# Routing on x with the norm's gain in the routing weights, the mean taken by halves, the first expert slab behind the first gather piece, and unread matmuls in TensorE's waits

**Trace summary.** One profiled execution on the slowest core, in us unless ns is written; L12 is line 12 of the kernel. 1 busy time (PEld: TensorE's weight loads), 2 busy tenths in 40 slices (PEclk: granted clock), 3 DMA queues, 4 the chain that ended last, 5 costly groups with the idle time before them and its releaser, 6 DMA issues. The chain is left out here.

```text
span 2012.9 us, 21154 instructions
## 1 busy us (share of the span) xinstructions
PE 1710.6 (85%) x9170; PEld 1124.7 (56%) x9170; DVE 546.0 (27%) x1111; ACT 341.6 (17%) x729; POOL 0.2 (0%) x4
## 2 busy tenths in 40 slices
PE   8999976666666999998566766599999999999999
PEld 7788522122222878874122312177888878888744
DVE  4853210010000675421000100036473333210000
ACT  2241200000000413211000000012341434110000
POOL 0000000000000000000000000000000000000000
PEclk9999898788888999999887988899999999999999
DMA  8446799999999734479999999973434332343441
GB/s 362 169 174 242 317 427 428 427 427 427 428 427 427 307 145 171 171 289 428 427 427 427 427 428 428 427 298 138 131 140 144 116 111 75 127 161 142 151 167 63
DMA packets 40464, 560.98 MB, mean 279 GB/s; under 512 B 4624, under 2 KB 4752, under 8 KB 5904
## 3 DMA queue, kind: packets, MB, share of 16 engines
q1 hardware_dynamic: 40368, 559.57, 68.6%
HBM read 558.50 MB, written 1.05 MB: 278 GB/s over the span
## 5 line engine op out<-in xcount | busy, mean ns | idle before, releaser
L1660 PE MATMUL ps<-late,ring 128*128 128x256 f32 (+1 forms) x1312 | 289.2, 382 | 0.6 <-DVE b_sc L2286 0.6
L1660 PEld LDWEIGHTS ps<-late,ring 128*128 128x128 f32 (+1 forms) x1312 | 246.5, 189 | 42.2 <-issue 4.6
L574 PE MATMUL ps<-late,ring 128*128 128x256 f32 x1088 | 239.5, 380 | 0.0
L1223 PE MATMUL ps<-ring,hB 128*32 128x512 f32 x1088 | 160.8, 720 | 91.3 <-DMA ring<-in_stream 91.3
L574 PEld LDWEIGHTS ps<-late,ring 128*128 128x128 f32 x1088 | 205.6, 190 | 31.1 <-issue 3.7
L1223 PE MATMUL ps<-l_extra,hB 128*32 128x512 f32 x800 | 115.4, 703 | 54.5 <-DMA l_extra<-in_stream 54.5
L1223 PEld LDWEIGHTS ps<-ring,hB 128*32 128x32 f32 x1088 | 35.2, 121 | 205.0 <-issue 128.3
L1235 PE MATMUL ps<-ring,l_work 128*32 128x512 f32 x608 | 79.8, 652 | 48.1 <-DMA ring<-in_stream 41.4
L1922 PE MATMUL ps<-ring 128*128 128x512 f32 x256 | 110.0, 592 | 0.0
L1333 DVE TENSOR_TENSOR l_work<-ps,l_work 128x512 f32<-128x512 f32 x16 | 11.1, 692 | 350.8 <-ACT l_work L1308 350.8
L990 DVE SCALAR_TENSOR_TENSOR l_extra<-l_extra,lpar 128x256 f32<-128x256 f32 x232 | 102.1, 481 | 3.6
(11 more groups left out here) (325 smaller groups left out, 1779.2 us busy)
## 6 DMA issues: line engine op xcount, KB each, us to landing
ring<-in_stream SPq DMA_DIRECT2D x166, 2048.0 KB, 38.6
l_extra<-in_stream SPq DMA_DIRECT2D x70, 2048.0 KB, 48.9
late<-in_stream SPq DMA_DIRECT2D x16, 2048.0 KB, 49.6
ring<-in_stream SPq DMA_DIRECT2D x6, 1792.0 KB, 13.9
ring<-in_stream SPq DMA_DIRECT2D x4, 1344.0 KB, 7.8
ring<-in_stream SPq DMA_DIRECT2D x2, 1764.0 KB, 9.6
ring<-in_stream SPq DMA_DIRECT2D x2, 1024.0 KB, 8.1
l_extra<-in_stream SPq DMA_DIRECT2D x2, 1024.0 KB, 49.2
```

What stands on the lines that cost most here:

```text
L574: mm = self.nc.tensor.matmul(out[:, m * T:(m + 1) * T], w[:, k, c * P:(c + 1) * P], src[:, k, :], start=(k == 0), stop=(k == kc - 1))
L1223: mm = nc.tensor.matmul(out[js, :], x_slots[:, c, js], w[:, 0, j * D + at:j * D + at + FF], start=(c == 0), stop=(c == DC - 1))
L1660: mm = nc.tensor.matmul(out[0:width, m * T:(m + 1) * T], w[:, k, (c0 + m) * width:(c0 + m + 1) * width], src[:, k, :], start=(k == 0), sto ...
```

**Old kernel.**

- time, median of 3 runs: 2009.08 us (2007.23 to 2013.55)
- profiled execution: 2015.02 us, span 2012.9 us
- TensorE matmuls busy: 1710.6 us (85%)
- VectorE busy: 546.0 us (27%)
- ScalarE busy: 341.6 us (17%)
- DMA: 560.98 MB, mean 279 GB/s
- mean granted TensorE clock: 0.936

**Computes.**

```python
def _hier_moe(h, w_rg, b_rg, w_re, b_re, w_gate, w_up, w_down):
    ...
    lg = (hf @ w_rg + b_rg).astype(jnp.float32)                 # 4 groups
    pg = jax.nn.softmax(lg, axis=-1)
    gsel = jnp.argmax(lg, axis=-1)
    le = (hf @ w_re + b_re).astype(jnp.float32).reshape(T, N_EXPERT_GROUPS, EXPERTS_PER_GROUP)
    le_sel = jnp.take_along_axis(le, gsel[:, None, None], axis=1)[:, 0]
    top_v, top_i = lax.top_k(le_sel, TOP_K_IN_GROUP)            # 2 of 8 experts
    gate = jnp.take_along_axis(pg, gsel[:, None], axis=1) * jax.nn.softmax(top_v, axis=-1)
    ...
        hb = jax.nn.silu(xb @ w_gate[e]) * (xb @ w_up[e])
        return hb @ w_down[e]
    ...

def first_block(x, p, ...):
    for i in range(DEPTH):                                      # DEPTH = 2
        h = _rms_norm(x, norm_mix[i])
        z = h @ w_in[i]
        ...                                                     # attention, convolution, gates
        merged = jax.nn.sigmoid(ga) * y_a + jax.nn.sigmoid(gb) * y_b
        x = x + merged @ w_out[i]
        h2 = _rms_norm(x, norm_ffn[i])
        x = x + _hier_moe(h2, w_route_group[i], b_route_group[i], w_route_expert[i],
                          b_route_expert[i], w_exp_gate[i], w_exp_up[i], w_exp_down[i])
        g_ple = jax.nn.sigmoid(_rms_norm(x, norm_ple[i]) @ w_ple_gate[i])
        x = x + g_ple * (p[i] @ w_ple_proj[i])
    return _rms_norm(x, norm_final)
```

**Change tried.** The routing weights are multiplied with the norm's gain on VectorE ahead of the last projection, and the routing matmuls read `xT` and not `hA`. The last `w_out` bank is added and squared in two halves; its two squares go straight into the mean, which now has a bank for each half of the tokens, and the other three banks are summed on VectorE as before. In a layer's first quad the second gather piece is put behind the first slab. Matmuls whose result nobody reads are put ahead of three waits of TensorE: twelve at the start of the program, four before the placement in each layer, and seven at the end of the last layer's block.

```diff
@@ Layers.__init__ @@
+        self.idle = self.put[0]
...
-                              ln_mean=(6,), ln_var=(7,), ..., route=(4, 5), mean_ffn=(6,),
+                              ln_mean=(6,), ln_var=(7,), ..., route=(4, 5), mean_ffn=(6, 7),
...
             pe.wait_ge(sem_ready, c + 1)
             mm = self.nc.tensor.matmul(out[:, 0:T], self.const[:, C_ONE:C_ONE + P], src[:, c, :], start=(c == 0), stop=(c == chunks_ - 1))
         mm.then_inc(self.filled[stage], 1)
+
+    def keep_busy(self, bank, moving, count):
+
+        for _ in range(count):
+            self.nc.tensor.matmul(bank[:, 0:T], moving[:, 0:P], moving, start=True, stop=True)
 
     def mean_square(self, pe, claim, name):
 
...
 
         self.nc.scalar.activation(self.sq[name][:, pair(b), :], self.xT[:, pair(b), :], ACT.Square).then_inc(self.squares[name], 1)
 
-    def sum_bank(self, dve, step, name, b):
+    def sum_bank(self, dve, step, name, b, last=3):
 
         dve.wait_ge(self.squares[name], b + 1)
         if b:
             step.settle()
             acc = flat(self.sq[name][:, 0:2, :])
             i = self.nc.vector.tensor_tensor(acc, acc, flat(self.sq[name][:, pair(b), :]), ALU.add)
-            if b == 3:
+            if b == last:
                 i.then_inc(self.sums[name], 1)
             else:
                 step(i)
...
 
         def route(ks):
             for k in ks:
-                pe.wait_ge(self.scaled["ffn"], k + 1)
+                if k == DC - 2:
+                    pe.wait_ge(self.x_half, 1)
+                else:
+                    pe.wait_ge(emptied["w_out"], k // 2 + 1)
                 for t in range(TT):
-                    mm = nc.tensor.matmul(routes[t][:, 0:ROUTES], self.hA[:, k, t * P:(t + 1) * P], route_w[:, k, :],
+                    mm = nc.tensor.matmul(routes[t][:, 0:ROUTES], self.xT[:, k, t * P:(t + 1) * P], route_w[:, k, :],
                                           start=(k == 0), stop=(k == DC - 1))
                     if k == DC - 1:
                         mm.then_inc(filled["route"], 1)
...
                     routes.extend(claim("route", t) for t in range(TT))
                     route(range(4))
             store.free(i, filled["w_out"], 2 * n + 2)
-        route(range(4, DC))
-        out = claim("mean_ffn", 0)
+        means = [claim("mean_ffn", t) for t in range(TT)]
+
+        def mean_ffn(cs):
+            for t in range(TT):
+                for c in cs:
+                    mm = nc.tensor.matmul(means[t][:, 0:1], self.sq["ffn"][:, c, t * P:(t + 1) * P], self.const[:, C_ONE:C_ONE + 1],
+                                          start=(c == 0), stop=(c == DC - 1))
+                if c == DC - 1:
+                    mm.then_inc(filled["mean_ffn"], 1)
+
+        route(range(4, DC - 2))
         pe.wait_ge(self.sums["ffn"], 1)
-        for t in range(TT):
-            for c in range(2):
-                mm = nc.tensor.matmul(out[:, t:t + 1], self.sq["ffn"][:, c, t * P:(t + 1) * P], self.const[:, C_ONE:C_ONE + 1],
-                                      start=(c == 0), stop=(c == 1))
-        mm.then_inc(filled["mean_ffn"], 1)
+        mean_ffn(range(2))
+        route(range(DC - 2, DC))
+        for c in (DC - 2, DC - 1):
+            pe.wait_ge(self.squares["ffn"], c - 2)
+            mean_ffn((c,))
 
         for b in range(4):
             out = claim("htok", b)
             t, h = b // 2, b % 2
             for c in range(4):
+                if t == 0:
+                    pe.wait_ge(self.scaled["ffn"], 4 * h + c + 1)
                 mm = nc.tensor.transpose(out[:, c * P:(c + 1) * P], self.hA[:, 4 * h + c, t * P:(t + 1) * P], ident)
             mm.then_inc(filled["htok"], 1)
 
         out = claim("place", 0)
+        self.keep_busy(out, self.const[:, C_UPTO:C_UPTO + T], 4)
         pe.wait_ge(self.mask_ready, 1)
         mask = self.gate_over
         upto, one = self.const[:, C_UPTO:C_UPTO + P], self.const[:, C_ONE:C_ONE + P]
...
             sc_act(self.conv[:, c, :], self.conv[:, c, :], ACT.Silu, bias=self.param(layer, "ln_conv_b", c),
                    scale=self.param(layer, "ln_conv_g", c)).then_inc(self.conv_act, 1)
         self.warm(step, ACT.Sqrt)
-        for b in range(4):
+        for b in range(3):
             act.wait_ge(emptied["w_out"], b + 1)
             self.square_bank("ffn", b)
-        act.wait_ge(filled["mean_ffn"], 1)
-        sc_act(self.small[:, 1, 0:TT], bank("mean_ffn")[:, 0:TT], ACT.Sqrt, bias=self.eps(), scale=1.0 / D).then_inc(emptied["mean_ffn"], 1)
+        for c in (DC - 2, DC - 1):
+            if c == DC - 2:
+                act.wait_ge(self.x_half, 1)
+            else:
+                act.wait_ge(emptied["w_out"], 4)
+            sc_act(self.sq["ffn"][:, c, :], self.xT[:, c, :], ACT.Square).then_inc(self.squares["ffn"], 1)
+        for t in range(TT):
+            act.wait_ge(filled["mean_ffn"], t + 1)
+            sc_act(self.small[:, 1, t:t + 1], bank("mean_ffn", t)[:, 0:1], ACT.Sqrt, bias=self.eps(), scale=1.0 / D).then_inc(emptied["mean_ffn"], 1)
         self.warm(step, ACT.Exp)
         act.wait_ge(self.lmax_ready, 1)
         for b in range(4):
...
             vec.tensor_tensor(flat(merged[:, pair(b), :]), flat(merged[:, pair(b), :]), raw[:, b % 2],
                               ALU.add).then_inc(emptied["y_b"], 1)
 
-        for b in range(4):
+        for c in range(DC):
+            at = layer * L_COLS + L_ROUTE + c * ROUTES
+            w = self.lpar[:, at:at + ROUTES]
+            step(vec.tensor_scalar(w, w, param(layer, "norm_ffn", c), None, ALU.mult))
+        for b in range(3):
             dve.wait_ge(filled["w_out"], b + 1)
             x = flat(xT[:, pair(b), :])
             vec.tensor_tensor(x, x, bank("w_out", b)[:], ALU.add).then_inc(emptied["w_out"], 1)
             dve.wait_ge(emptied["w_out"], b + 1)
             self.scale_by_gain(layer, "ffn", range(2 * b, 2 * b + 2))
-            self.sum_bank(dve, step, "ffn", b)
+            self.sum_bank(dve, step, "ffn", b, 2)
+        dve.wait_ge(filled["w_out"], 4)
+        for c, done in ((DC - 2, self.x_half), (DC - 1, emptied["w_out"])):
+            vec.tensor_tensor(xT[:, c, :], xT[:, c, :], bank("w_out", 3)[:, (c - DC + 2) * T:(c - DC + 3) * T], ALU.add).then_inc(done, 1)
+        dve.wait_ge(emptied["w_out"], 4)
+        self.scale_by_gain(layer, "ffn", range(DC - 2, DC))
         self.routing(dve, step, layer, n0)
 
     def routing(self, dve, step, layer, n0):
...
                 step(f(t))
             step.settle()
 
-        dve.wait_ge(emptied["mean_ffn"], 1)
-        step(vec.reciprocal(self.r_tok[:], self.small[:, 1, 0:TT]))
-        step.settle()
         bias = self.lpar[:, layer * L_COLS + L_BIAS:layer * L_COLS + L_COLS]
         for t in both:
+            dve.wait_ge(emptied["mean_ffn"], t + 1)
+            step(vec.reciprocal(self.r_tok[:, t:t + 1], self.small[:, 1, t:t + 1]))
+            step.settle()
             dve.wait_ge(filled["route"], t + 1)
             vec.scalar_tensor_tensor(logit[:, t], self.bank("route", t)[:, 0:ROUTES], self.r_tok[:, t:t + 1], bias, ALU.mult, ALU.add)\
                 .then_inc(emptied["route"], 1)
...
         if q0 == 0:
             pe.wait_ge(self.emptied["htok"], 4)
         gather(n0, 0)
-        gather(n0, 1)
         for q in range(q0, q1):
             n = n0 + q - q0
             if q > q0:
                 pe.wait_ge(self.hid_ready, n)
             for c in range(DC):
-                if q == q0 and c in (2, 4):
-                    gather(n, c // 2 + 1)
+                if q == q0 and c in (1, 2, 4):
+                    gather(n, {1: 1, 2: 2, 4: 3}[c])
                 if c % 2 == 0:
                     pe.wait_ge(self.x_copied, 4 * n + c // 2 + 1)
                 gate_up(q, n, c)
...
                 if c == 6 and q == q0:
                     turn_put(n)
             if q == 0:
-                pe.wait_ge(self.emptied["mean_ffn"], 1)
+                pe.wait_ge(self.emptied["mean_ffn"], TT)
                 pe.wait_ge(self.emptied["place"], 1)
             if q < q1 - 1:
                 if q > q0:
...
                     inputs.wait_p(pe, layer - 1)
                     self.moe_tensor(pe, layer - 1, SPLIT, QUADS, 0, claim)
                     self.ple_tensor(pe, claim, layer - 1)
+                    if not head:
+                        pe.wait_ge(self.emptied["ple_gate"], 2)
+                        self.keep_busy(self.ps[3], self.const[:, C_UPTO:C_UPTO + T], 7)
                 else:
+                    pe.wait_ge(self.idle_set, 1)
+                    self.keep_busy(self.ps[7], self.idle, 12)
                     inputs.wait(pe)
                 if head:
                     self.front_tensor(pe, claim, layer, inputs)
...
                     self.moe_vector(dve, SPLIT, QUADS, 0)
                     self.ple_vector(dve, step, layer - 1, head)
                 else:
+                    self.nc.vector.memset(self.idle, 0.0).then_inc(self.idle_set, 1)
                     inputs.wait(dve)
```

(6 more changed lines are left out.)

**Estimate beforehand.** The prediction took the weight stream to bind each MoE stage and TensorE's own chain the second block. It summed 2.7 + 1.5 + 2 + 2.5 = 8.7 us off 2009.1, so 2000.4 us, range 1994.5 to 2007.

**Effect.** Run time stayed within half a per cent, down by 0.29%.

The changed kernel takes 2004.33 us (median of 10 runs, 2002.84 to 2007.67), against 2009.11 us for the kernel before (median of 10, 2007.10 to 2013.55) on the same chip. The ratio is 0.9971, 95% interval 0.9963 to 0.9979, which at 2009 us is 5.8 us less, between 4.2 and 7.4; the two medians differ by 4.8 us. The profiled execution took 2002.88 us, with a span of 2001.1 us.

What follows compares the result with a forecast made beforehand.

Steps and rivals of the forecast that it cites:

- The MoE stage is bound by the weight stream: Each MoE stage: DMA idles until the first expert slab has been used, so moving that slab's end moves the whole stage.
- 2.7 us for layer 1's first slab: Layer 1 routing: the first slab ends near 895.9 and not 898.6, if unread matmuls keep the clock up.
- 1.5 for layer 0's: Layer 0 routing: 1.5 us taken, against about 3.5 us gained if the clock's drop during the transposes stays away.
- If layer 0's fall during the transposes stayed: Layer 0: eight half-speed unread records take some 3.5 us of a 0.8 wait, pushing the placement back 2 to 3.
- The mean by halves gives nothing: Mean's stretch: eight more matmul records, about a microsecond, against the wait removed; no gain.
- 2 us from a warm start: Program start: fourteen records take about 3.0 us instead of 5.47; a warm TensorE gives 2 us.
- 2.5 us in the second block: Second block's first 32 records: seven unread matmuls save 3.2 us and delay the barrier by perhaps 0.7.

**Why the prediction was right in its direction and too large.**

The change was forecast to save 8.7 us (2000.4 us, range 1994.5 to 2007); it saves 5.8 (4.2 to 7.4) by the ratio of the runs, 4.8 by their medians, and takes 2004.33 us. The main cause is TensorE's clock, kept up by matmuls that nobody reads. Without all of them, and with the rest of the change in place, the kernel took as long as before (ratio 1.0004, 0.9994 to 1.0015). They alone, added to the kernel before, gave 0.9975 (0.9966 to 0.9984), against 0.9971 for the whole change. The groups of four ahead of the placement (where TensorE counts each expert's tokens with VectorE's mask) matter most: without them alone the ratio was 0.9996 (0.9987 to 1.0005). In the traces, the gather and first slab behind that wait took 1.3 to 2.8 us longer in all eight stretches (two layers of four traces) that lack these groups than in the eight that have them.

- **The MoE stage is bound by the weight stream, and the end of the first expert slab moves all of it: right.** In eight traces the time from that slab's end in layer 0 to the last output bank of layer 1 was 656.7 to 657.3 us, while the slab's end itself moved by more than 5 us.
- **2.7 us for layer 1's first slab and 1.5 for layer 0's, if the clock stays up: right in mechanism, and near in sum partly by luck.** From the last output bank to the end of the first slab, the four traces without unread matmuls before the placement average 15.35 us in the two layers, and the four with them 13.51: 3.7 us for both layers. By layer it is 1.6 us in layer 1 and 2.1 in layer 0: the first term was 1.1 us too large, the second 0.6 too small. The terms were read from one execution, though. In the trace of before, the first slab ran at half clock for most or part of its length (2.98 and 2.52 us). In a second trace of the same kernel it took 1.92 us in both layers, and the stretch was 14.6 and 14.8 us, not 17.1 and 16.0. Against that one the changed kernel's 13.1 and 13.8 save 2.5 us, not 4.2.
- **If layer 0's fall during the transposes stayed, the unread matmuls would push the placement back by 2 to 3 us: wrong in size.** In the trace of the changed kernel the fall came in layer 1 and not in layer 0 (transposes 2.87 us, and not 1.94). The eight unread records took 2.69 us and not 3.5, and the mask waited 0.9 us. With both gather pieces put back ahead of the slab, layer 0 had the fall (transposes 3.47 us), and there the mask waited 0.8 us.
- **The mean by halves gives nothing: right, so far as it is measured.** From the last bank to the mask it is 7.8 us with it, and 7.65 in layer 1 of the kernel before, both at full clock up to the mean. Up to the end of layer 0's first slab, where neither trace shows a fall of the clock, it is 13.10 us with it and 13.08 without. The change without it and without routing on x had the ratio 0.9960 (0.9946 to 0.9973), which does not differ from 0.9971 beyond the intervals.
- **2 us from a warm start: 1.4.** The last bank of layer 0 is at 207.0 us on average in the five traces that have the warm start, and at 208.4 in the three that have not. In the changed kernel the warm matmuls reach the second half of their first slab before it has landed, and wait 0.56 us for it. That wait was not in the sum.
- **2.5 us in the second block, 3.2 saved and 0.7 paid at the barrier: right.** Its first 32 records took 10.1 us in both traces of before and 7.13 in all five with the unread matmuls ahead of them. The gap from the last real matmul to the block's first one grew from 3.12 to 3.89 us. That is 2.2 us net. In the kernel without unread matmuls they took 8.82, so the saving may be smaller in another execution.

The step that missed is thus the size of the clock's terms, above all 2.7 us for layer 1's first slab (1.6 on average) and 2 us at the start (1.4): half-clock times of one execution were taken for the kernel's. That execution took 2015.02 us, where the median was 2009.08 and the slowest timed run 2013.55; this stood in the table of before and was a warning. With 3.7, 1.4 and 2.2 from the traces the sum is 7.3 us, inside the measured interval near its upper end, and what separates it from 5.8 is not shown; with the second trace of before in place of the average it is 2.5 + 1.4 (0.7 against that trace) + 2.2, 5.4 to 6.1 us.

The Trainium skill, page "TensorE: Matmul & The Clock Gate", section "What's actually happening", says that the activity window by which the clock is set is free-running and does not reset when a kernel starts. The traces are in line with that: in two executions of the kernel before, the same transposes of layer 0 took 3.65 and 1.94 us.

**What stays open.** The ratios of the whole change and of the change without the placement groups differ by 5.0 us of time, with about 2.4 us of uncertainty; the two stretches explain 3.7 on average, and 4.3 between these two traces. So nothing more need be behind it, but the traces show something more. From its stage of 128 narrow records on, the second block took 455.6 to 455.7 us in all four traces with the placement groups, and 457.4, 457.4, 460.3 and 460.2 us in the four without, by falls of the clock. Whether that is chance or follows from the earlier stages wasn't tried. The traces are also not the middle of their runs: the four with the placement groups are of executions 0.4 to 2.3 us under their kernels' medians, the one without these groups alone is 3.1 us above, and the first of before 5.9 us above. So differences between traces are larger than those of the times. Nor is it shown why the start and the end groups, worth 3.6 us by their stretches, bring at most 2.6 us in the time of the kernel that has only them.

**What to carry to other kernels.**

Where a stage's start hangs on a few short steps of TensorE behind matmuls of few moving columns and a wait for VectorE, see which clock they ran at. Unread matmuls that fit into the wait can be worth more than a new order of the real ones: here, with 256 moving columns each, about 5 us against 0.26 us a layer for the order of slab and gather. Size them so that they end before the wait does, or they delay what they are to help: here the step behind them started 0.8 to 0.9 us late in four of eight stretches, those with the transposes slowed, and they still paid. And before a half-clock time from a trace goes into a sum, look at where the profiled execution stands among the timed ones, and take a second trace where it stands outside.

**What the runs showed of the hardware that I had not expected.**

- The clock fell while TensorE was busy. In the trace of before it went from 1.00 to 0.50 near 211.3 us, in the stretch below; TensorE had run matmuls of 40 moving columns and then of 1 column, and went on with transposes of 128. In the changed kernel without unread matmuls it was busy for all of the 6 us to 212, at 1.00, and the clock was 0.53 in the next 2 us, busy throughout.

```profile
210.00:212.00 2.00, 1.99 (x16) 1.91 (x16) 0.69 (x1) 0.00 (x0) 0.00 (x0) 0.82 0.58 213
```

- One program's executions spread widely: the kernel before took from 2006.3 to 2015.3 us in the 42 runs timed with the experiments, the changed kernel from 2002.8 to 2007.7 in ten.
- At the start of the program the view by stretches gives a granted clock of 1.00, but the first fourteen records of before took 5.47 us, 0.39 us each, against 0.216 later. Behind the twelve unread matmuls the same first records took 0.245 us each. So at the start of a program the length of the matmuls, and not this figure, tells how fast TensorE runs.
